# A gated mLSTM and convolution layer on eight cores: new order of the memory step, Pool scaling the front's tiles

## The diff under test

Four things are moved. Front: `norm_x` has Pool multiply by the reciprocal root; the nine front tiles get eight buffers; a list says up to which tile the norms stand ahead of each K projection; of eight transposed blocks, six are evicted on VectorE and two on ScalarE in the prefix and the front (not in the other transposes); SyncE asks for the x tiles behind the first four only when the fifth weight has landed, not the third. The wait of Pool for an x buffer (`allow_w`) stands at the same K projection, with other loads in the buffer by then. Gates of the prefix: two K projections of stage 0 are taken out of the later list and put behind the Q projections. Memory step: K, A and D get fixed banks among 4 to 7, K's scaling is four ScalarE operations in place of one of VectorE, the state update, the scaling of the old state and D are cut into halves, and the positions of all parts are new. Second stage's x: each tile is asked for one job earlier.

```diff
--- before.py
+++ after.py
@@ -275,6 +275,7 @@
         nsb = at("F", 16384, [128, 512])
         shn = [at("F", 18432 + i * 2048, [128, 512]) for i in range(2)]
         bkbc = at("E", 3 * 2048, [128, 512], BF16)
+        xfr = [at("E", 8192 + i * 2048, [128, D], BF16) for i in range(4)]
 
 
         r_wslot = RL("wslot", NSLOT)
@@ -474,7 +475,7 @@
             for _ in transp_blocks(*a):
                 pass
 
-        def transp_blocks(tiles, dst, col0, r_dst, G, r_G, sh0):
+        def transp_blocks(tiles, dst, col0, r_dst, G, r_G, sh0, act_every=2):
 
             n = sum(p for _, _, p in tiles)
             for k in range(8):
@@ -484,7 +485,7 @@
                     S.op("pe", lambda e: e.matmul(psum[:, b, c:c + p], lhsT=a[0:p, k * 128:(k + 1) * 128], rhs=identb[0:p, 0:p], start=True, stop=True),
                          reads=[r_a, r_const], writes=[r_bank[b]], inc=(c + p == n))
                     c += p
-                if k % 2 == 0:
+                if k % act_every == 0:
                     S.op("act", lambda e: e.activation(out=dst[:, k, col0:col0 + n], in_=psum[:, b, 0:n], func=AF.Identity,
                                                        bias=modc[:, sh0 + k:sh0 + k + 1], scale=G[:, k:k + 1]),
                          reads=[r_bank[b], r_G, r_mod], writes=[r_dst[k]])
@@ -654,24 +655,44 @@
             i = xbuf[n]
             assert XQ["held"][i] == n
             p = xseq[n][1]
-            norm_to(xt[i][0:p, :], [r_xt[i]], dst[0:p, :], r_dst, p)
+            src = xt[i][0:p, :]
+            sd, r_sd = rms_root(src, [r_xt[i]], p)
+            rs, r_rs = recip(sd, r_sd, p)
+            S.op("pool", lambda e: e.tensor_scalar(out=dst[0:p, :], in0=src, scalar1=rs, scalar2=None, op0=ALU.mult),
+                 reads=[r_xt[i], r_rs], writes=[r_dst])
             del XQ["held"][i]
             ask_x()
 
-        def xprefix(c):
-            norm_x(c, xnp[c], r_xnp[c])
+        front_tiles = []
+        r_xfr = RL("xfr", 4)
+
+        def x_tile(n):
+
+            if n < NPF:
+                norm_x(n, xnp[n], r_xnp[n])
+                return
+            f = n - NPF
+            t_, r_ = (xnb[f], r_xnb[f]) if f < 4 else (xfr[f - 4], r_xfr[f - 4]) if f < 8 else (xnb[0], r_xnb[0])
+            front_tiles.append((t_, r_, xseq[n][1]))
+            norm_x(n, t_, r_)
+
+        XN = [0]
+
+        def norm_upto(n):
+            while XN[0] < n:
+                x_tile(XN[0])
+                XN[0] += 1
 
         S.dma("pool", bvbc[:], brow_d[:, 512:1536].partition_broadcast(128), writes=[r_bv])
         ask_x(4)
         if plan is not None:
-            k_, v_ = r_wslot[W["slot_of"][2]].w
+            k_, v_ = r_wslot[W["slot_of"][4]].w
             S._wait("sp", {k_: v_})
         ada_cols(2)
         ada_cols(3)
         ada_cols(0)
         ask_x()
-        for c in range(4):
-            xprefix(c)
+        norm_upto(4)
         ada_cols(1)
         gain(G1, r_G1, 8, PC_GMIX)
 
@@ -680,7 +701,7 @@
         si_k = load_w("in", IN_K)
 
         def tgroup(g):
-            transp([(xnp[c], r_xnp[c], PLAST if c == NPF - 1 else 128) for c in range(g * 4, g * 4 + 4)], hTp[g % 2], 0, r_hTp[g % 2], G1, r_G1, SH1)
+            transp([(xnp[c], r_xnp[c], PLAST if c == NPF - 1 else 128) for c in range(g * 4, g * 4 + 4)], hTp[g % 2], 0, r_hTp[g % 2], G1, r_G1, SH1, 4)
 
         def kproj(c):
             g, o = c // 4, (c % 4) * 128
@@ -694,26 +715,14 @@
                  reads=[r_bank[b], r_bk], writes=[r_kwp[c]])
             gate_mm(src, r_src, c, o, p, GBK)
 
-        front_tiles = []
-
-        def front_norm(f):
-            j = state["xnb"]
-            state["xnb"] = (j + 1) % 4
-            norm_x(NPF + f, xnb[j], r_xnb[j])
-            front_tiles.append((xnb[j], r_xnb[j], xseq[NPF + f][1]))
-
         tgroup(0)
-        for g in range(4):
-            for i in range(4):
-                if g < 3:
-                    xprefix(g * 4 + 4 + i)
-                elif i < 3:
-                    front_norm(i)
-                if g < 3 and i == 3:
-                    tgroup(g + 1)
-                kproj(g * 4 + i)
-            if g == 1:
+        for c in range(NPF):
+            norm_upto((5, 6, 7, 8, 10, 11, 13, 14, 16, 17, 18, 20, 21, 22, 23, 24)[c])
+            if c == 7:
                 allow_w(6, r_xt[xbuf[13]])
+            if c in (3, 7, 11):
+                tgroup(c // 4 + 1)
+            kproj(c)
         gate_evac(graw, r_graw, GBK, 0, NPF - 1, 128)
         gate_evac(graw, r_graw, GBK, NPF - 1, NPF, PLAST)
         state["resv"] = set()
@@ -819,21 +828,22 @@
             def rd_qk(r, h, c):
                 return [r[h][i] for i in tbi(chunks[c][0], chunks[c][1])]
 
+            XB = 4
+
             def at_K(c):
                 t0, p, _ = chunks[c]
-                b = next_bank()
+                b = XB + 2
                 for h in range(4):
                     S.op("pe", lambda e: e.matmul(psum[0:p, b, h * 128:(h + 1) * 128], lhsT=kT[:, h, t0:t0 + p], rhs=identb[:], start=True, stop=True),
                          reads=rd_qk(r_k, h, c) + [r_const], writes=[r_bank[b]], inc=(h == 3))
-                S.op("dve", lambda e: e.tensor_tensor(out=ktok[0:p, c, :].rearrange("p (h d) -> p h d", h=4),
-                                                      in0=psum[0:p, b, :].rearrange("p (h d) -> p h d", h=4),
-                                                      in1=wG[0:p, c * 4:c * 4 + 4].rearrange("p (h o) -> p h o", o=1).to_broadcast([p, 4, 128]), op=ALU.mult),
-                     reads=[r_bank[b], r_gout], writes=[r_ktok[c]])
+                for h in range(4):
+                    S.op("act", lambda e: e.activation(out=ktok[0:p, c, h * 128:(h + 1) * 128], in_=psum[0:p, b, h * 128:(h + 1) * 128], func=AF.Identity,
+                                                       scale=wG[0:p, c * 4 + h:c * 4 + h + 1]), reads=[r_bank[b], r_gout], writes=[r_ktok[c]])
 
             def at_A(c):
                 j = c % 2
                 t0, p, _ = chunks[c]
-                b = next_bank()
+                b = XB + 3
                 for h in range(4):
                     S.op("pe", lambda e: e.matmul(psum[0:p, b, h * 128:h * 128 + p], lhsT=kT[:, h, t0:t0 + p], rhs=qT[:, h, t0:t0 + p], start=True, stop=True),
                          reads=rd_qk(r_k, h, c) + rd_qk(r_q, h, c), writes=[r_bank[b]], inc=(h == 3))
@@ -842,12 +852,10 @@
                                                                  scalar=wG[0:p, c * 4 + h:c * 4 + h + 1], in1=maskf[0:p, 0:p], op0=ALU.mult, op1=ALU.mult),
                          reads=[r_bank[b], r_gout, r_const], writes=[r_Sm[j]])
 
-            def at_old(c):
-                for h in range(4):
+            def at_old(c, hh):
+                for h in hh:
                     S.op("act", lambda e: e.activation(out=Cb[:, h, :], in_=C32[:, h, :], func=AF.Identity, scale=sold[:, c * 4 + h:c * 4 + h + 1]),
                          reads=[r_C32[h], r_gout], writes=[r_Cb[h]])
-
-            XB = 4
 
             def at_X(c):
                 j = c % 2
@@ -860,9 +868,9 @@
                 S.op("act", lambda e: e.activation(out=Xs[0][0:p], in_=psum[0:p, XB:XB + 4, 0:257], func=AF.Copy),
                      reads=r_bank[XB:XB + 4], writes=[r_Xs[0]], own=True)
 
-            def at_new(c):
+            def at_new(c, hh):
                 p = chunks[c][1]
-                for h in range(4):
+                for h in hh:
                     pb = XB + h
                     S.op("pe", lambda e: e.matmul(psum[:, pb, 0:257], lhsT=ktok[0:p, c, h * 128:(h + 1) * 128], rhs=vaug[0:p, c, h, :], start=True, stop=True),
                          reads=[r_ktok[c], r_v[c]], writes=[r_bank[pb]])
@@ -903,11 +911,11 @@
                     S.op("act", lambda e: e.activation(out=hm[jh][0:p, h * 256:(h + 1) * 256], in_=Xs[0][0:p, h, 0:256], func=AF.Identity, scale=f4[j][0:p, h:h + 1]),
                          reads=[r_Xs[0], r_f4[j]], writes=[r_hmb[jh]])
 
-            def at_D(c):
+            def at_D(c, halves):
                 j = c % 4
                 t0, p, _ = chunks[c]
-                for half in range(2):
-                    b = next_bank()
+                for half in halves:
+                    b = XB + half
                     for kk in range(4):
                         k = half * 4 + kk
                         S.op("pe", lambda e: e.matmul(psum[:, b, kk * 128:kk * 128 + p], lhsT=hm[j][0:p, k * 128:(k + 1) * 128], rhs=identb[0:p, 0:p],
@@ -1016,11 +1024,12 @@
 
 
             lo, hi = (0, 1), (2, 3)
-            parts = [(-0.7, at_K), (-0.7, at_A), (0.2, at_X), (0.3, at_new), (0.3, at_den), (0.45, lambda c: at_sq(c, lo)), (0.55, lambda c: at_sq(c, hi)),
-                     (0.65, at_f), (0.75, lambda c: at_hm(c, lo)), (0.85, lambda c: at_hm(c, hi)), (1.45, at_D)]
-            per = nblk / (nch + 0.6)
-            todo = [((c + f) * per, i, fn, c) for c in range(nch) for i, (f, fn) in enumerate(parts)]
```

(28 more changed lines are left out.)

## What the kernel has to compute

```python
def reference(x, c, ...):
    mod = silu(c) @ w_ada + b_ada                      # shift, scale, gate, twice
    h = rmsnorm(x, g_norm_mix) * (1.0 + sc1) + sh1
    x = x + gt1 * mixer(h, ...)
    h = rmsnorm(x, g_norm_ffn) * (1.0 + sc2) + sh2
    x = x + gt2 * conv_ffn(h, ...)
    return rmsnorm(x, g_final)

# in mixer(h): proj = h @ w_in + b_in gives xin, bg, cg, q, k, v, o, ig, fg, gate_c, gate_m
# mlstm_chunkwise(q, k, v, ig, fg), by chunks of 128 positions, for each head:
#   C_next = s_old * C + s_new * (w_loc * k)^T v       # the state, 128 x 256, and its n
#   num = wts @ v + s_inter * (q @ C_prev)             # wts = exp(Dlog - m) * (q k^T), causal
#   h = num / max(|den|, exp(-m))                      # then a norm per head, times sigmoid(o)
```

## The kernel as it stood

| what | before |
|---|---|
| time, median of 3 runs | 1375.95 us (1372.84 to 1376.09) |
| the profiled execution's own time | 1372.99 us |
| its span, slowest core | 1371.7 us |
| PE busy | 1263.1 us (92%) |
| DVE, ACT, POOL busy | 697.5, 529.2, 76.5 us (51%, 39%, 6%) |
| longest waits of PE in all | L403 for ada weights 38.5 us; L484 for xnb of L453 14.0; L867 for ACT's L860 9.1; L691 for a w_in weight 4.7 |
| chain: the prefix's K weight | from 5.01 us for 45.41 us |
| chain: last eviction of the prefix's K (L693) | at 93.67 us |
| chain: end of the Q projections, first state matmul (L1348) | 125.6 us, 133.9 us |
| DMA issues to 130 us | 16 + 7 x tiles of 512 KB, 4 ada and 7 w_in weights of 1024 KB |

### One profiled run, no edit

The page is one execution under the profiler, slowest core; times in us unless marked ns, Lnnn a source line. Parts: engine busy times, 40 slices in busy tenths (PEclk is TensorE's granted clock), DMA queues, the critical chain, the costliest instruction groups (busy, mean ns, idle before and its releaser), DMA issues.

```text
span 1371.7 us, 21457 instructions; the slowest of 8 cores (1362.9 to 1371.7 us)
## 1 busy us (share of the span) xinstructions
PE 1263.1 (92%) x7662; PEld 690.8 (50%) x7662; DVE 697.5 (51%) x1268; ACT 529.2 (39%) x1013; POOL 76.5 (6%) x149
## 2 busy tenths in 40 slices
PE   0677999997899999999998999989999999999998
PEld 0354455665656665666654444444444444444443
DVE  0574332576843346555654423378732365556534
ACT  2464122654522225544433331465522245544202
POOL 1000000000000000000000000000000000100000
PEclk9997999999999999999999999999999999999999
DMA  9988024267493646343252782505346074441503
GB/s 174 233 194 136 1 39 75 50 107 124 85 189 60 106 91 131 69 81 63 46 111 85 175 154 54 101 1 93 84 101 112 13 152 93 74 81 32 108 0 123
DMA packets 35128, 130.38 MB, mean 95 GB/s; under 512 B 2764, under 2 KB 3020, under 8 KB 35024
## 3 DMA queue, kind: packets, MB, share of 16 engines
q0 software_dynamic: 24944, 93.74, 40.6%
q1 hardware_dynamic: 10080, 35.27, 7.8%
HBM read 214.34 MB, written 8.39 MB: 162 GB/s over the span
## 4 chain that ended last, share of the span: by engine, by line
PE 83%; DVE 6%; DMA 4%; ACT 3%; issue 3%; POOL 0%; DVEq 0%; ACTq 0%; SPq 0%; POOLq 0%
PE psum L508 54%; PE psum L1258 11%; PE psum L1113 4%; PE psum L793 4%; DMA wslot<-w_in 3%; PE psum L1348 2%; PE psum L691 2%; PE psum L484 1%; DVE C L869 1%; DVE arena L841 1%; ACT arena L860 1%; PE psum L867 1%; DMA arena<-bada_row 1%; ACT sqj L433 1%; PE psum L418 1%
## 5 line engine op out<-in xcount | busy, mean ns | idle before, releaser
L508 PE MATMUL psum<-arena,wslot 128*128 128x512 bf16 (+1 forms) x4640 | 830.7, 339 | 11.6 <-DVE arena L915 3.8
L508 PEld LDWEIGHTS psum<-arena,wslot 128*128 128x128 bf16 x4640 | 452.5, 98 | 372.0 <-issue 31.6
L1187 DVE SCALAR_TENSOR_TENSOR arena<-arena,pcol_t 128x1028 f32<-128x1028 f32 (+1 forms) x88 | 113.3, 1287 | 92.8 <-ACT arena L1184 88.2
L1258 PE MATMUL psum<-wslot,arena 128*128 128x512 bf16 x704 | 153.2, 380 | 1.5 <-ACT arena L488 1.5
L1258 PEld LDWEIGHTS psum<-wslot,arena 128*128 128x128 bf16 x704 | 68.8, 98 | 84.2 <-issue 2.2
L1069 ACT ACTIVATE arena<-psum,pcol_t 128x512 bf16<-128x512 f32 (+1 forms) x80 | 47.9, 603 | 162.2 <-PE psum L508 161.1
L433 ACT ACTIVATE sqj<-arena 128x1024 bf16<-128x1024 f32 (+1 forms) x49 | 51.6, 1054 | 137.6 <-DVE arena L1261 96.0
L1189 ACT ACTIVATE arena<-arena 128x1028 f32<-128x1028 f32 (+1 forms) x44 | 46.6, 1059 | 121.1 <-DVE arena L1187 121.1
L1073 DVE TENSOR_TENSOR arena<-psum,arena 128x512 f32<-128x512 f32 (+1 forms) x40 | 23.3, 585 | 73.4 <-PE psum L508 72.5
L1113 PE MATMUL psum<-wslot,arena 128*128 128x512 bf16 (+1 forms) x272 | 60.3, 379 | 0.2 <-DVE arena L492 0.2
L793 PE MATMUL psum<-wslot,arena 128*128 128x512 bf16 (+1 forms) x272 | 59.2, 379 | 0.0
(11 more groups left out here) (176 smaller groups left out, 1084.8 us busy)
## 6 DMA issues: line engine op xcount, KB each, us to landing
wslot<-w_in POOLq DMA_DIRECT2D x32, 1024.0 KB, 12.2
arena<-xin SPq DMA_DIRECT2D x32, 512.0 KB, 16.1
wslot<-w_ada POOLq DMA_DIRECT2D x12, 1024.0 KB, 13.3
wslot<-w_up_a POOLq DMA_DIRECT2D x10, 1024.0 KB, 10.1
wslot<-w_up_g POOLq DMA_DIRECT2D x10, 1024.0 KB, 11.8
wslot<-w_down POOLq DMA_DIRECT2D x8, 1024.0 KB, 9.0
y<-arena SPq DMA_DIRECT2D x16, 512.0 KB, 2.7
xt<-xin SPq DMA_DIRECT2D x15, 512.0 KB, 5.2
```

Source lines behind the costliest of these rows:

```text
L508: S.op("pe", lambda e: e.matmul(psum[:, b, 0:n], lhsT=wv[:, k, wcol0:wcol0 + 128], rhs=src[:, k, t0:t0 + n], start=(k == 0), stop=(k == 7) ...
L1187: S.op("dve", lambda e: e.scalar_tensor_tensor(out=t3[:, T0:NT], in0=a_s[:, s_ + T0:s_ + NT], scalar=pcol[:, cw + s_:cw + s_ + 1], in1=t3[ ...
L1258: S.op("pe", lambda e: e.matmul(psum[:, b, :], lhsT=act_t[jj][:, t0:t0 + 128], rhs=wv[:, jj % 8, :], start=(jj == 0), stop=(jj == NFF - 1) ...
```

## Forecast, written ahead of the run

TensorE, busy for 92% of the span, was taken as the bound. Gains of 8 + 6 + 3 + 14 + 2 = 33 us, less some 3 for Pool, gave about 30: 1346 us, range 1326 to 1364.

## On the chip

Run time stayed within half a per cent, up by 0.26%.

The changed kernel took 1377.91 us (median of 7 runs) beside 1373.83 us before (7 runs): a ratio of 1.0026, with a 95% interval of 1.0014 to 1.0037. The forecast was 1346 us; the kernel became some 4 us slower. Each ratio is to the kernel before as timed anew beside that run: 1372.57 us for the first four experiments, 1373.48 us for the last two.

A forecast was written before the change was run, and what follows sets the result against it.

The forecast's parts named there:

- scale the tiles "early": Front: eight buffers and Pool scaling ready tiles early; VectorE evictions then set the pace, about 11 us plus 2 of gates.
- The wait for an x load in Pool's queue: Front: Pool stands in its queue behind the wait for an x load, a loss of some 3 us.
- The front's other gain, 8 us and 3 of clock: Front: tiles ready early and a start some 2 us forward win 8 us; a better clock wins 3 us.
- the earlier start: Front: the first five weights come ahead of most x, bringing the start some 2 us forward.
- The low stretch that the forecast saw: Front, after the prefix: the granted clock of TensorE is 0.61 where the nine front tiles are normalised.
- K projections under the gates, 6 us: Gates of the prefix: two K projections fill TensorE's near-idle time from about 126 to 134 us, winning 6 us.
- The memory step, 14 us and 2 of clock: Both stages' memory step: own banks, smaller pieces and K's scaling on ScalarE win 14 us, and clock 2 us.
- half of TensorE's idle time: Memory step: half of the idle 19.2 us (260 to 400) and 7.1 us (850 to 950) comes back, 14 us.
- The way to the other side: ScalarE's K copies ahead of evictions and Pool's late tiles make new waits, about 1382 us; slower given 0.05.

The follow-up runs named there:

- the first four experiments: Changed kernel with VectorE scaling, 1357.73 us; with the front of before, 1360.6; with x behind the third weight, 1375.22; with Pool's wait ahead of the norms, 1370.73.
- the last two: Kernel before with Pool's scaling alone, 1413.56 us; changed kernel with the front of before and A's bank handed round, 1361.88 us.

## Review

### Why the prediction was wrong

**The main cause: Pool's multiply.** The prediction let Pool scale the tiles "early" and charged 3 us for it in all, for a wait in its queue; it never set a price for the multiply itself, and that is the step that failed. On Pool one tile of 128 x 1024 took 2.83 us, on VectorE 0.75. The 25 tiles make 25 x 2.83 = 71 us, and Pool was at them from 34 to 125 us; in the kernel before, the K projections of the prefix lasted 43 us (from 50.6 to 93.7) and now end 17.8 us later. With the multiply put back on VectorE and nothing else altered, the kernel took 1357.73 us in place of 1377.91, 1.1% faster than before rather than 0.26% slower. With Pool's multiply alone put into the kernel before, it took 1413.56 us, 3.0% more, of which some 17 us, by estimate, came by a lower granted clock of TensorE behind the front (two cores that kept a higher clock in one run had spans of 1390 to 1394 us, the others 1406 to 1412). Both directions agree: Pool's multiply made the kernel slower, by setting the pace of the front. It did so twice over, since the x loads waited 30.9 us for Pool to free their buffers, and TensorE's transposes 31.7 us for its tiles.

The Trainium skill, GPSIMD Engine Reference, section 3.1 (Elementwise — side-by-side cycle accounting), counts about 2.6 cycles per element on Pool's cores to 1 on VectorE, the 2.6 for an operation of two input tensors, and its section 4.1 (Engine selection) says to keep elementwise work on VectorE, though it calls operations of one input "roughly line-rate". By the warning, the multiply would have been the rival to the forecast; by the last remark it would not. The trace bears out the warning and not the remark: one tensor input, and still 3.8 times VectorE's time.

**The wait for an x load in Pool's queue.** It was named, and put at 3 us. It cost 5 to 7: with the wait set ahead of the norms, so that it fell on a tile that had landed, the kernel took 1370.73 us (ratio 0.9987) in place of 1377.91 (1.0026). These microseconds are part of what the multiply cost, since with VectorE scaling Pool has no tile standing behind the wait. In the changed order the buffer waited for had been handed to a later tile by the time that Pool came to the wait.

**The front's other gain, 8 us and 3 of clock.** With VectorE scaling, the front of the change ended its V projections at 212.9 us; with the whole front of before but the rest of the change they ended at 216.2. So eight buffers, the new places, the evictions and the order of the loads gave 3 us together, not 11; the two times, 1357.73 and 1360.6 us, are too close to tell apart beyond doubt. With VectorE scaling the earlier weights brought the first K matmul forward by 6 us, to 44.4, but the tiles of the second group, asked for behind them, then came one at a time and TensorE stood still 7.6 us: from its first to its last K matmul the prefix took 51.0 us in place of 43.1. The prediction counted the earlier start and not what it put back in the queue. And the clock, which was to rise, fell: from 60 to 100 us, where TensorE had been at 1.00 and 0.97 of full speed before, it had 0.76 in the changed kernel, where it was busy for only 12 of each 20 us. The low stretch that the forecast saw moved on with the work: from 100 to 120 us the clock was 0.84 in place of 0.61, from 120 to 140 us 0.64 in place of 0.83.

**K projections under the gates, 6 us.** With the front of before and the rest of the change, the V projections ended 3.5 us earlier than before. The mechanism fits, the size was about half.

**The memory step, 14 us and 2 of clock.** With the front of before and the rest of the change the kernel took 1360.6 us. In it the first stage's stretch from the last V matmul to the first output matmul fell from 282.1 to 274.0 us, but in the second stage the same stretch grew from 251.8 to 253.6. About 6 us, not 16, clock included: in the changed kernel it rose to 1.00 and 0.99 from 260 to 340 us (0.96 and 0.93 before) and fell to 0.90 from 340 to 400 us (0.93) and to 0.97 in the second stage (0.98). The step that failed was to take half of TensorE's idle time as won (half of 19.2 and 7.1 us would be 13.2, not 14) because the work was cut finer and moved off VectorE. Scaling K cost VectorE 0.68 us per chunk of 128 positions before and costs ScalarE four operations of 0.36 now; the state update's matmul waited for ScalarE's copy of X for 11.0 us in all with the new step and for 9.1 before, and the matmul of A (q with k) got a new wait of 8.7 us for its fixed bank. With A's bank handed round again that wait was gone and the time was the same, 1361.88 beside 1360.6 us: the first stage's stretch fell to 271.8 us and the second's rose to 255.6, and other waits on VectorE's queue came up. So A's fixed bank is not why the gain was small; that the order in VectorE's queue holds TensorE there is likely, not shown. Why the second stage lost while the first gained was not isolated. The earlier loads of the second stage's x, the fourth thing moved, had no term in the forecast, and from the first output matmul to the next V matmul only 0.9 us were won.

**The range.** 1326 to 1364 us held neither the measured time nor any version with Pool's multiply; all versions without it (1357.73 to 1361.88) lie inside. The way to the other side was named, with Pool late, at 1382 us, but given 1 chance in 20.

### What to carry to other kernels

Before an idle engine is given work, put a price on the instruction itself from a row of that engine with that shape; where there is none, treat the price as open, multiply it by the count, and widen the range. An idle engine that also issues loads, and whose reads free the buffers of other loads, can be on the path at once. A wait placed by program order must be looked at again when the work around it moves: the buffer that it names may belong to a later tile by then.

### What was not expected of the hardware

Pool took the same 2.83 us for a tile of 4 partitions as for one of 128, both of 1024 columns; so did VectorE, with 0.74 and 0.75 us. One engine's slowness cost more than its own waits: with Pool's multiply alone in the kernel before, TensorE was busy for only 7.6 us from 120 to 140 us, in short bursts at a granted clock of 0.50, and the clock was 0.76 to 0.81 in the 60 us behind, with TensorE busy for 20 of 20 us in two of those three stretches; in the kernel before, it was 1.00 in those three. That the bursts are what kept the clock low afterwards is not shown.
